# SyncE issues w_mod's loads in the order in which VectorE frees buffers, row sums stand singly, and the block product p2 comes directly behind a chunk's last tile

## The edit

The row sums get a table of places. `MOD_AFTER` and `MOD_FIRST` name steps of VectorE's order and how many sums come behind each, one in most places, two in some; `mod_sums(i, name)` counts the sums up to there. The first chunk takes 15 sums, the second and third 23 each, the fourth 3.

SP issues the `wm` loads instead of ACT (`wm_upto`), woven into its order of weight loads where the sum stands that frees the buffer.

The block product p2 moves: TensorE's order in chunks 1 to 3 becomes `up 0, p2, up 1, p5, p6, up 2, p4, up 3, p3`. The halves of the weight buffer that p2, p5 and p6 use change with it (`W_HALF`, `W_BEFORE`), and a second list, `SPLITS`, counts the weight splits, whose order is now another than that of the products.

VectorE's and ACT's orders follow: the lower part of p1 stands ahead of p7's weight split, p5's and p2's splits stand before the chunk's end, s4 and the additions move, and the loads of SP and POOL are put in a new order.

```diff
 NT_1, NT_2, NT_CTX, NT_3, NT_4 = 0, 4, 8, 10, 14
 MOD_TILES, CTX_TILES = 6 * KT, 2 * KT
 MOD_SUMS = MOD_TILES + CTX_TILES
-MOD_STEPS = 24
-
-
-def mod_sums(t):
-
-    return max(0, min(MOD_SUMS, -(-MOD_SUMS * t // MOD_STEPS)))
+MOD_AFTER = (("s2", 1), ("+p2", 1), ("p6w", 1), ("p6", 1), ("s4", 1), ("u2", 2), ("p4w", 1), ("p4", 1), ("+p6", 1),
+             ("p3w", 1), ("p3", 1), ("+p4", 2), ("p1w", 2), ("p1", 1), ("s3", 1), ("+p3", 1), ("p7w", 1), ("p7", 1),
+             ("u3", 1), ("u0", 1))
+MOD_FIRST = (("top", 2), ("p1w", 3), ("u2", 4), ("p1", 1), ("s3", 1), ("p7w", 1), ("p7", 1), ("u3", 1), ("u0", 1))
+
+
+def mod_sums(i, name):
+
+    n = 0
+    for j in range(NCH):
+        for e, k in MOD_AFTER if j else MOD_FIRST:
+            n += k
+            if (j, e) == (i, name):
+                return min(n, MOD_SUMS)
 
 
 def mod_tile(e):
...
-PRODUCTS = ("p1", "p7", "p5", "p6", "p2", "p4", "p3")
-ADDED = ("p7", "p6", "p2", "p4", "p3")
+PRODUCTS = ("p1", "p7", "p2", "p5", "p6", "p4", "p3")
+SPLITS = ("p1", "p7", "p5", "p2", "p6", "p4", "p3")
+ADDED = ("p7", "p2", "p6", "p4", "p3")
...
-W_HALF = {"p1": 1, "p7": 0, "p5": 0, "p6": 1, "p2": 0, "p4": 1, "p3": 0}
-W_BEFORE = {"p1": (1, "p4"), "p7": (1, "p3"), "p5": (0, "p7"), "p6": (0, "p1"), "p2": (0, "p5"), "p4": (0, "p6"),
-            "p3": (0, "p2")}
+W_HALF = {"p1": 1, "p7": 0, "p2": 0, "p5": 1, "p6": 0, "p4": 1, "p3": 0}
+W_BEFORE = {"p1": (1, "p4"), "p7": (1, "p3"), "p2": (0, "p7"), "p5": (0, "p1"), "p6": (0, "p2"), "p4": (0, "p5"),
+            "p3": (0, "p6")}
 
+
+
+def split_n(i, p, v=1):
+
+    return 2 * (len(SPLITS) * i + SPLITS.index(p)) + v + 1
...
-                out += [(p, i - 1, 0) for p in (("p5", "p6"), ("p2",), ("p4",), ("p3",))[c]]
+                out += [(p, i - 1, 0) for p in (("p2",), ("p5", "p6"), ("p4",), ("p3",))[c]]
...
+            wm_next = [2]
+
+            def wm_upto(i, name):
+
+                while wm_next[0] < MOD_TILES and mod_end(mod_before(wm_next[0])) <= mod_sums(i, name):
+                    u = wm_next[0]
+                    sp.wait_ge(wm_used, mod_end(mod_before(u)))
+                    sp.dma_start(wm[mod_slot(u)][:], t["w_mod_turned"][u]).then_inc(wm_loaded[mod_slot(u)], 16)
+                    wm_next[0] += 1
+
             def mlp_loads(b):
+                mods = wm_upto if b is M1 else (lambda i, name: None)
                 for i in range(NCH):
                     if i:
-                        up_half(b, i, 1)
                         up_half(b, i, 2)
+                        mods(i, "s2")
+                        mods(i, "p6")
+                        mods(i, "u2")
+                        up_half(b, i, 3)
+                        mods(i, "p4w")
                         if i < FAST:
-                            load_b12(b, i)
                             load_b11(b, i)
+                            mods(i, "p3w")
+                            load_b22(b, i)
+                        else:
+                            mods(i, "p3w")
+                            plain_unit(b, 0, 2)
+                            plain_unit(b, 0, 3)
+                    if i < FAST:
+                        if i:
+                            mods(i, "+p4")
+                        mods(i, "p1")
+                        mods(i, "p7w")
+                        load_b21(b, i)
+                        mods(i, "u3")
+                        up_half(b, i + 1, 0)
+                        mods(i, "u0")
+                        up_half(b, i + 1, 1)
+                        if i + 1 < FAST:
+                            load_b12(b, i + 1)
                         else:
                             plain_unit(b, 0, 0)
                             plain_unit(b, 0, 1)
-                        up_half(b, i, 3)
-                        if i < FAST:
-                            load_b22(b, i)
-                        else:
-                            plain_unit(b, 0, 2)
-                            plain_unit(b, 0, 3)
-                    if i < FAST:
-                        load_b21(b, i)
-                        up_half(b, i + 1, 0)
...
             up_half(M1, 0, 2)
             load_b11(M1, 0)
             load_b12(M1, 0)
+            wm_upto(0, "top")
             load_b22(M1, 0)
+            wm_upto(0, "p1w")
+            wm_upto(0, "u2")
             up_half(M1, 0, 3)
...
+            def add_second(b, i):
+                for v in range(2):
+                    pool.wait_ge(b.y_raw[v], 16 * (2 * i + 1))
+                    add_block(b, raw_y[v][:], b.y_summed[v], i, 1, 1, v)
+
             def add_blocks(b):
+                add_second(b, 0)
                 for i in range(FAST):
                     for v in range(2):
-                        pool.wait_ge(b.y_raw[v], 16 * (2 * i + 1))
-                        add_block(b, raw_y[v][:], b.y_summed[v], i, 1, 1, v)
-                    for v in range(2):
-                        pool.wait_ge(b.down_lo, down_n(i, "p1", v))
+                        pool.wait_ge(b.down_lo, split_n(i, "p1", v))
                         add_block(b, raw_x[v][:], b.x_summed[v], i, 0, 1, v)
                     for v in range(2):
-                        pool.wait_ge(b.down_lo, down_n(i, "p5", v))
+                        pool.wait_ge(b.down_lo, split_n(i, "p5", v))
                         add_block(b, raw_x[v][:], b.x_summed[v], i, 1, 1, v)
+                    if i + 1 < FAST:
+                        add_second(b, i + 1)
                     for v in range(2):
-                        pool.wait_ge(b.down_lo, down_n(i, "p6", v))
+                        pool.wait_ge(b.down_lo, split_n(i, "p6", v))
                         add_block(b, raw_x[v][:], b.x_summed[v], i, 1, 0, v)
...
-            def modulation(t_):
-
-                for u in range(2, MOD_TILES):
-                    if mod_sums(t_ - 2) < mod_end(mod_before(u)) <= mod_sums(t_ - 1):
-                        act.wait_ge(wm_used, mod_end(mod_before(u)))
-                        wm_load(u)
...
-                if i:
-                    act.wait_ge(b.h_summed, h_sum_n(i - 1, "s2" if c < 4 else "s4"))
+                if i and c < 4:
+                    act.wait_ge(b.h_summed, h_sum_n(i - 1, "s2"))
+                elif i:
+                    act.wait_ge(b.parts_lo, product_n(i - 1, "p4") + 1)
...
                 for i in range(NCH):
                     if i:
                         relu_2(b, i - 1, 7)
+                        part_high(b, i - 1, "p2")
                         up_high(b, i, 1, [0])
                         part_high(b, i - 1, "p5")
                         up_high(b, i, 1, [1])
+                    relu_2(b, i, 0)
+                    if i:
                         down_high(b, i - 1, "p6")
                         part_high(b, i - 1, "p6")
-                    relu_2(b, i, 0)
-                    if i:
-                        down_high(b, i - 1, "p2")
-                        part_high(b, i - 1, "p2")
-                        down_high(b, i - 1, "p4")
-                        part_high(b, i - 1, "p4")
                     relu_2(b, i, 1)
                     up_high(b, i, 2)
                     if i:
+                        down_high(b, i - 1, "p4")
+                        part_high(b, i - 1, "p4")
                         down_high(b, i - 1, "p3")
...
                     relu_2(b, i, 3)
                     if i < FAST:
+                        part_high(b, i, "p1")
                         down_high(b, i, "p7")
-                        part_high(b, i, "p1")
+                        part_high(b, i, "p7")
                         relu_2(b, i, 4)
                         up_high(b, i, 3)
-                        part_high(b, i, "p7")
                         relu_2(b, i, 5)
                         up_high(b, i + 1, 0)
                         down_high(b, i, "p5")
+                        down_high(b, i, "p2")
                         relu_2(b, i, 6)
...
-            def modulation(t_):
-
-                for e in range(mod_sums(t_ - 1), mod_sums(t_)):
+            mods_done = [0]
+
+            def modulation(i, name):
+
+                first, mods_done[0] = mods_done[0], max(mods_done[0], mod_sums(i, name))
+                for e in range(first, mods_done[0]):
                     u, j = mod_tile(e), 1 if e < 2 * CTX_TILES and e % 2 == 0 else 0
                     r = MOD_TILES + u if j else u
                     if e == 0:
```

More of the change, by code:

```diff
@@ L661, in load_b11 @@
                     if i:
-                        sp.wait_ge(b.down_lo, down_n(i - 1, "p4", v))
+                        sp.wait_ge(b.down_lo, split_n(i - 1, "p4", v))
                     elif b is M1:
@@ L682, in load_b22 @@
                     if i:
-                        sp.wait_ge(b.down_lo, down_n(i - 1, "p3", v))
+                        sp.wait_ge(b.down_lo, split_n(i - 1, "p3", v))
                     else:
@@ L1097, in _, with modulation @@
             xt_high(NT_2 + 3, 3)
[L1100 to L1106 removed]
+            def modulation(c):
+                if c == 6:
```

(13 more changed lines are left out.)

67 lines of the change are left out of this document (37 added, 30 removed).

## What the kernel has to compute

```python
hid = jnp.square(jax.nn.relu(jnp.einsum('bsd,df->bsf', hn, w_up)))   # 512 x 4096
x = x + jnp.einsum('bsf,fd->bsd', hid, w_down)                       # block 1
...
return jnp.square(jax.nn.relu(h @ w1)) @ w2                          # block 2
```

## The kernel as it stood

| quantity | value |
|---|---|
| median of three runs | 1200.86 us |
| the profiled execution | 1197.57 us |
| its span | 1195.8 us |
| TensorE busy | 1136.6 us, 95% |
| VectorE busy | 783.7 us, 66% |
| ACT busy | 530.0 us, 44% |
| mean DMA rate | 137 GB/s |
| mean granted TensorE clock | 0.98 of full speed |

### One profiled run, no edit

One profiled execution on the slowest core, in us unless ns is written; L12 is line 12 of the kernel. 1 busy time (PEld: TensorE's weight loads), 2 busy tenths in 40 slices (PEclk: granted clock), 3 DMA queues, 4 the chain that ended last, 5 costly groups with the idle time before them and its releaser, 6 DMA issues.

```text
span 1195.8 us, 15877 instructions
## 1 busy us (share of the span) xinstructions
PE 1136.6 (95%) x5973; PEld 921.9 (77%) x5973; DVE 783.7 (66%) x1142; ACT 530.0 (44%) x888; POOL 83.3 (7%) x71
## 2 busy tenths in 40 slices
PE   7999999996899689969999999999999999999997
PEld 6877776795688577858879887668888888888886
DVE  6786577766876577678488613775846555538735
ACT  7754354543443253344453200673555445436431
POOL 0000000010110010000000000610001101000000
PEclk9999999998899889989999999999999999999999
DMA  9412211276696779853533312117256747655301
GB/s 311 134 48 71 71 54 36 71 206 202 174 259 182 228 203 284 254 156 106 177 106 101 124 52 71 47 55 228 73 141 135 194 129 171 150 138 144 139 1 70
DMA packets 94030, 164.24 MB, mean 137 GB/s; under 512 B 7394, under 2 KB 40194, under 8 KB 93954
## 3 DMA queue, kind: packets, MB, share of 16 engines
q1 hardware_dynamic: 68482, 99.12, 25.5%
q0 software_dynamic: 13056, 25.17, 12.4%
q10 hardware_dynamic: 12416, 38.95, 9.5%
HBM read 160.28 MB, written 2.14 MB: 136 GB/s over the span
## 4 chain that ended last, share of the span: by engine, by line
PE 72%; DVE 12%; DMA 7%; ACT 4%; issue 3%; ACTq 0%; POOL 0%; DVEq 0%
PE gemm L1417 14%; PE gemm L1419 14%; PE gemm L1418 14%; DMA wm<-in_w_mod_turned 4%; PE gemm L1774 4%; PE gemm L1776 4%; PE gemm L1775 4%; DVE junk L2341 2%; PE aux L1774 2%; PE aux L1775 2%; PE aux L1776 2%; PE aux L1665 1%; DVE w_lo L2365 1%; PE gemm L1705 1%; DMA raw_x<-in_w_down 1%
## 5 line engine op out<-in xcount | busy, mean ns | idle before, releaser
L1417 PE MATMUL gemm<-xt_hi,w_hi 128*128 128x512 f32 (+1 forms) x704 | 254.2, 361 | 0.3 <-DVE xt_lo L2036 0.3
L1418 PE MATMUL gemm<-xt_lo,w_hi 128*128 128x512 f32 (+1 forms) x704 | 253.6, 360 | 0.0
L1419 PE MATMUL gemm<-xt_hi,w_lo 128*128 128x512 f32 (+1 forms) x704 | 253.4, 360 | 0.0
L1417 PEld LDWEIGHTS gemm<-xt_hi,w_hi 128*128 128x128 f32 x704 | 132.7, 188 | 20.8 <-DVE xt_lo L2036 0.5
L1418 PEld LDWEIGHTS gemm<-xt_lo,w_hi 128*128 128x128 f32 x704 | 132.7, 189 | 19.9
L1419 PEld LDWEIGHTS gemm<-xt_hi,w_lo 128*128 128x128 f32 x704 | 132.7, 188 | 19.9
L1171 ACT ACTIVATE h<-gemm 128x512 f32<-128x512 f32 x64 | 38.1, 595 | 181.3 <-PE gemm L1419 173.7
L2341 DVE CUSTOM_DVE_ANT_0 junk<-wm,c_wide 128x1024 bf16<-128x1024 f32 x64 | 78.3, 1224 | 34.2 <-DMA wm<-in_w_mod_turned 30.5
L2356 DVE TENSOR_TENSOR w_lo<-raw_u,w_hi 128x1024 fp32r<-128x1024 f32 x56 | 66.6, 1221 | 49.1 <-ACT w_hi L1129 49.0
L1774 PE MATMUL gemm<-w_hi,part_hi 128*128 128x512 f32 x240 | 93.5, 390 | 1.2 <-DVE x L2421 1.2
L1776 PE MATMUL gemm<-w_hi,part_lo 128*128 128x512 f32 x240 | 93.4, 389 | 0.0
(11 more groups left out here) (309 smaller groups left out, 2165.6 us busy)
## 6 DMA issues: line engine op xcount, KB each, us to landing
wm<-in_w_mod_turned ACTq DMA_DIRECT2D x48, 512.0 KB, 5.6
w_raw<-in_w_in SPq DMA_DIRECT2D x31, 512.0 KB, 4.7
raw_u<-in_w_up SPq DMA_DIRECT2D x28, 512.0 KB, 4.5
raw_u<-in_w_mlp_in SPq DMA_DIRECT2D x28, 512.0 KB, 4.1
raw_x<-in_w_down POOLq DMA_DIRECT2D x18, 512.0 KB, 9.7
raw_x<-in_w_mlp_out POOLq DMA_DIRECT2D x18, 512.0 KB, 6.6
w_raw<-in_w_out SPq DMA_DIRECT2D x16, 512.0 KB, 4.7
raw_y<-in_w_down SPq DMA_DIRECT2D x16, 512.0 KB, 5.7
```

The lines of the kernel that those rows point to most:

```text
L1417: pe.matmul(bank, lh, rh, start=(k == 0), stop=False)
L1418: pe.matmul(bank, lh, rl, start=False, stop=False)
L1419: mm = pe.matmul(bank, ll, rh, start=False, stop=(k == KT - 1))
```

## A guess before measuring

Bound: TensorE's first-MLP idle and slow time, 50.4 us, nearly all idle from VectorE's late lower parts. 50.4 - (6.2 + 0 + 2 + 6.0 + 2.3) = 33.9 us won: 1163.7 profiled, 1167 us with 3.3 for the median; range 1154 to 1188.

## Timing with the edit

The kernel now needs 2.9% less time.

The changed kernel takes 1164.2 us (median of 4 runs, 1162.96 to 1165.71) against 1199.88 us for the kernel before on the same chip: ratio 0.9712, 95% interval 0.9679 to 0.9745, about 35 us or 2.9% less. Its profiled execution took 1163.96 us with a span of 1162.0 us, 33.8 us less than the span before. A later set of runs gave 1165.51 us and a ratio of 0.9726 (0.9698 to 0.9753).

The account below looks back on a forecast made before the run.

Parts of the forecast that it names:

- p5 and the 5.50 us before the second chunk: First MLP: no idle above 1 us at p5; the 5.50 us goes whole, p2's lower part 1.7 us early.
- First chunk: 3.9 us at p1 and 2.3 of restart: At the first p1, a late w_mod tile stalls 3.9 us, restart 2.3: 6.2 us lost, between 0 and 12.0.
- Second chunk: 2 us: Chunk 1: no DMA loss, some single waits that p4's 1.2 us do not cover: 2 us, 0 to 17.0.
- eats most of the 8.2 us of slack: Near 67 us of VectorE's walk: it waits some 6 us for a raw_u pair SP issues after a sum.
- Third chunk: 6.0 us by the DMA total and 2.3 of restart: Chunk 2: 83.2 us of DMA at share 0.95 takes 87.6 us, losing 6.0, plus one slow restart of 2.3.
- in time by about 3 us: At p4: the accumulating transfer behind p6's split lands 9.7 us later, about 3 us early.
- The second MLP: 0: Second MLP: no sums, no waits, 81.60 us a chunk; p7's later additions cost 0, at worst 1 us a chunk.
- What moved to the weights: SP's one queue: w_mod behind weight pairs would come later, speaking against the change; forecast kept 5.6 us a tile.
- rival four's ring: SP's queue, middle chunks: VectorE, ACT's copy and SP wait on each other in a ring; 1212 us, chance 0.06.
- Rival three: Old sums' place did not hold p5; stalls merely move to p4 and p2: about 1200 us, chance 0.05.
- Marks in the profile: Signs of being right: middle chunks about 84 and 90 us, DMA share above 0.9, w_mod waits below 3 us pieces.
- The parts of the change: ACT loses 46 issues and their waits to SP, whose further issues cost 0.

Follow-up runs that it names:

- only_C: Changed kernel with row sums again in groups at the old places and ScalarE issuing their loads, product order kept: 1212.08 us, ratio 1.0124.
- no_C: Kernel before, its product order kept, with row sums placed singly and SyncE issuing their loads: 1181.85 us, ratio 0.9869.
- x_first: Changed kernel, but GpSimd issues p6's raw_x transfers ahead of raw_y for the next chunk's second block: 1164.33 us, ratio 0.9712.
- wm_eighth: Changed kernel, but each w_mod transfer after each buffer's first brings 128 of 1024 columns, so results are not computed: 1151.13 us, ratio 0.9615.
- u_x_p1: Changed kernel with raw_u ahead of w_mod, p6's raw_x ahead of raw_y, one sum less before first-chunk p1's part split: 1152.93 us, ratio 0.9628.
- u_first: Changed kernel, but SyncE issues one pair of raw_u ahead of w_mod loads in each of the first three chunks: 1157.32 us, ratio 0.965.
- no_B: Changed kernel, but ScalarE issues w_mod's loads again, product order and single sums kept: 1158.69 us, ratio 0.9678.
- p7_first: Changed kernel, but VectorE does p7's additions ahead of p5's split instead of behind it: 1164.97 us, ratio 0.9712.
- p1_early: Changed kernel, but one of four row sums before p1's part split in the first chunk moves behind it: 1165.05 us, ratio 0.9712.
- u_x: Changed kernel with raw_u ahead of w_mod in SyncE's queue and p6's raw_x ahead of raw_y in GpSimd's: 1159.54 us, ratio 0.968.

## Review

### Why the prediction was right

The forecast of 1167 us (1163.7 for the profiled execution) met 1164.2 (1163.96). The gain in span is 33.8 us, forecast 33.9. That it agrees to 0.1 us is luck, since the terms do not: the losses left are 18.0 us where I had 16.5, and 1.4 us more were won than that leaves (50.4 - 18.0 = 32.4). The mechanism, late lower parts behind bursts of sums, held where it was tested (only_C, no_C). Term by term:

- **p5 and the 5.50 us before the second chunk.** Forecast: no wait at p5, p2 in time with 1.7 us in hand. The rows at 322.47, 406.00 and 498.32 us show no idle time. Right. only_C shows how narrow it was: with sums ahead of its lower part, p2 waits 12.24 us.
- **First chunk: 3.9 us at p1 and 2.3 of restart.** 3.90 measured, to the second digit. The product behind it takes 6.91 us instead of 5.44, so the slow stretch cost 1.47. The walk behind that number came close: its last sum stood at 275.3 us, and starts at 274.96.
- **Second chunk: 2 us.** 83.53 - 81.60 = 1.93 us. The size was right, by luck, and its place wrong: I put it on p4, and it is p7's additions (1.68 us). I had priced these at 0 from the second MLP, where VectorE is busy 45 of 81.6 us; in the first it is busy 71 and also waits 7.28 us for `raw_u` directly ahead of them. Elsewhere I had forecast that very wait, as some 6 us "that eats most of the 8.2 us of slack", but had not carried it on to the additions that stand behind it. p4 started in time here, at 338.79 us.
- **Third chunk: 6.0 us by the DMA total and 2.3 of restart.** 92.32 - 81.60 = 10.7 us measured. The term is 2.4 us too small, and its reason did not hold as put. I took the stretch to be limited by a share of 0.95 over the whole chunk; the chunk ran at 0.86. And 0.86 x 92.32 = 79.4 us of the DMA engines' time is less than the 83.2 that I had worked out, and less than the 81.60 us that TensorE needs. What it paid for was mainly one transfer, with a wait of 6.56 us and a product of 7.86 us for 5.44 behind it; late additions of p7 add 1.30. The `raw_x` behind p6's split took over 18 us, where I had used the median of 9.7 us and "in time by about 3 us". It stood behind 1 MB of `raw_y` in GpSimd's queue and among seven tiles of w_mod, in a stretch with a share of 1.09. x_first took the wait away by the queue order alone. The load matters too: with 20 MB less, both chunks take 81.6 us (wm_eighth). But u_x_p1, with the whole load, takes 87.26 us for this chunk, so about half of the 10.7 us was the order of transfers and sums and not their load.
- **The second MLP: 0.** 81.60 us a chunk, as forecast.
- **What moved to the weights.** Of the two outcomes of SyncE's single queue I had weighed only w_mod's. Tiles landed in 5.1 us (median; 3.5 to 9.2), against 5.6 before in the earlier trace rows, so w_mod did not land more slowly. The weights did: `raw_u` took 5.9 us against 4.5, and is issued later too, because SyncE takes its instructions in order and stands at a sum first. u_first, with one pair a chunk moved ahead of such a wait, is 7 us faster. The Trainium skill (DMA: Bandwidth & Descriptors, Queues, rings and completion order) says that descriptors within a queue are consumed in order. No run here shows that rule at work. u_first changes the time of issue, and `raw_u` still lands in 5.8 us there. It lands in 5.3 us with two queues (no_B) and in 4.7 us with SyncE's one queue and the old product order (no_C), so the single queue is not by itself what makes it slower; the cause stays open. Nothing of rival four's ring was seen, since single waits for tiles were 3.7 us at most and 14.9 us in all.
- **Rival three, "the stalls merely move",** had a chance of 0.05 for the whole loss. It is wrong for the gain, but something like it holds for the 18 us that remain (5.4, 1.9 and 10.7 in the three chunks): x_first, p7_first and p1_early each took a wait away and left the time where it was.
- **Marks in the profile.** p5 to p5 "about 84 and 90 us": 83.53 and 92.32. "DMA share above 0.9": not seen, 0.85 and 0.86. Waits for w_mod "in pieces below 3 us": the longest is 3.7. ACT no longer waits for sums: right.
- **The parts of the change.** I credited the loads' move to SyncE with freeing ACT. It frees ACT, and no_B shows no gain from that. The gain is that of single sums and product order together: the sums alone give 1.3%, and the order alone costs 1.2%.

u_x_p1 gains 6.6 us from an edit whose wait and slow restart were 5.7 us in u_x (3.96, and a product of 7.20 instead of 5.44). By the profiled executions 6.2 us are won by the first p5 (316.85 for 323.00 us), 0.6 in the second chunk and 1.0 in the third; single runs of these kernels lie up to 4 us apart. What stays open is why the later chunks gain too, and whether single sums with ScalarE's issue and the old product order would do better than no_C; this was not tried.

### What to carry to other kernels

Where one engine's stalls are all that is left, look for the pace of the chain that feeds it before taking a stall away: where the feeding engine's row behind the stall did not move, nothing was gained here. Side work on a shared engine belongs in single pieces behind what others wait for, and the tighter product order paid only once that was so. In a queue that blocks at waits, the transfer on which a chain hangs goes ahead of transfers that have slack.
